# Gate block reordered on VectorE, merged branches split by chunk, and one wait moved in a gated-branch decoder step

### What does this kernel compute?

```python
z = h @ w_in                       # u, v, h, Bg, Cg, a, g and three gates
glu = ac * jax.nn.sigmoid(gc)
conv_out_c, _ = causal_dwconv(hist_c, glu, conv_c_w)
merged = (gates[:, :, 0] * (ya @ w_branch[0]) + gates[:, :, 1] * (yb @ w_branch[1])
          + gates[:, :, 2] * (yc @ w_branch[2]))
x = x + gate1 * (merged @ w_out)
...
idx = jnp.take_along_axis(cand_idx, pos, axis=-1)
g = jax.nn.softmax(best, axis=-1)
a = jax.nn.gelu(jnp.einsum('td,thkd->thk', xb, expert_u[idx]))
out = jnp.einsum('thk,thkd->td', g * a, expert_v[idx])
```

### What does the change do?

In the gate block VectorE now makes the `one_j` pair, then adds the gates of the group before (`take_gates`), and makes `one_i` last; GpSimd starts on `one_j_ready`. In the third branch, ScalarE and VectorE split chunks 0 to 3 of `merged` in the step of branch tile 10, chunks 4 and 5 in that of tile 11, and 6 and 7 after it; TensorE runs the first two tiles of the output projection side by side over these three groups. In branches two and three both products of a step are multiplied by their gates before either is added to `merged`. The wait for `glu_ready` stands behind the first Bg product.

```diff
+                def merged_hi(ks):
+                    for k in ks:
+                        act.wait_ge(merged_ready, l * KC + (k + 1))
+                        act.copy(a_hi[:, k * T:(k + 1) * T], merged[:, k, :]).then_inc(mhi_ready, 1)
...
+                            if b == 2 and q >= 2:
+                                merged_hi(range(4) if q == 2 else range(4, 6))
                             act.wait_ge(prod, l * NM + (m + 2))
...
-                for k in range(KC):
-                    act.wait_ge(merged_ready, l * KC + (k + 1))
-                    own.link(act.copy(a_hi[:, k * T:(k + 1) * T], merged[:, k, :]))
-                    act.sem_inc(mhi_ready, 1)
+                merged_hi(range(6, KC))
...
+                def merged_lo(ks):
+                    for k in ks:
+                        dve.wait_ge(mhi_ready, l * KC + (k + 1))
+                        tt(a_lo[:, k * T:(k + 1) * T], merged[:, k, :], a_hi[:, k * T:(k + 1) * T].bitcast(F32), ALU.subtract
+                           ).then_inc(mlo_ready, 1)
...
+                            if b == 2 and q >= 2:
+                                merged_lo(range(4) if q == 2 else range(4, 6))
...
                                 release(m)
-                                if b:
-                                    own.link(tt(merged[:, d, :], merged[:, d, :], sig[:, d % 4, :], ALU.add))
+                                if b == 0:
+                                    dve.sem_inc(sig_used, 1)
+                            for d in (2 * q, 2 * q + 1) if b else ():
+                                own.link(tt(merged[:, d, :], merged[:, d, :], sig[:, d % 4, :], ALU.add))
                                 dve.sem_inc(sig_used, 1)
                                 if b == 2:
                                     dve.sem_inc(merged_ready, 1)
...
-                for k in range(KC):
-                    dve.wait_ge(mhi_ready, l * KC + (k + 1))
-                    own.link(tt(a_lo[:, k * T:(k + 1) * T], merged[:, k, :], a_hi[:, k * T:(k + 1) * T].bitcast(F32), ALU.subtract))
-                dve.sem_inc(merged_split, 1)
+                merged_lo(range(6, KC))
...
+                def one_hot_j(n):
 
                     dve.wait_ge(g_prod, l * NSUB + (n + 1))
-                    own.do(tt(one_i[:, n % 2], iota_b, of(rt[:, 0]), ALU.is_equal))
-                    own.link(tt(one_j[:, n % 2, 1], iota_b, of(rt[:, 1]), ALU.is_equal))
-                    own.link(tt(one_j[:, n % 2, 0], one_j[:, n % 2, 1].bitcast(F32), of(g_hi[:, :].bitcast(F32)), ALU.mult))
+                    own.link(tt(one_j[:, n % 2, 1], iota_b, of_group(rt[:, 1], n), ALU.is_equal))
+                    own.link(tt(one_j[:, n % 2, 0], one_j[:, n % 2, 1].bitcast(F32), of_group(g_hi[:, :].bitcast(F32), n), ALU.mult))
+                    dve.sem_inc(one_j_ready, 1)
+
+                def one_hot_i(n):
+
+                    own.link(tt(one_i[:, n % 2], iota_b, of_group(rt[:, 0], n), ALU.is_equal))
                     dve.sem_inc(one_ready, 1)
...
                     if G_FROM <= block < G_END - 1:
-                        one_hots(block - G_FROM + 1)
+                        one_hot_j(block - G_FROM + 1)
                     if G_FROM < block <= G_END:
                         take_gates(block - G_FROM - 1)
+                    if G_FROM <= block < G_END - 1:
+                        one_hot_i(block - G_FROM + 1)
                     split(l, T_EU + 4 + block, block % 4)
...
-                pe.wait_ge(glu_ready, l + 1)
                 for s in range(4):
                     weights(l, T_BB + s)
                     buffer(l, (T_BB - 4 + s) // 2, s % 2)
                     product(s % 2, s, chunk)
+                    if s == 0:
+                        pe.wait_ge(glu_ready, l + 1)
                     ada_step(l, T_BB + s)
...
-                pe.wait_ge(merged_split, l + 1)
+                for ks in (range(4), range(4, 6), range(6, KC)):
+                    for s in range(2):
+                        if ks[0] == 0:
+                            weights(l, T_O + s)
+                            buffer(l, G_O // 2, s)
+                        for k in ks:
+                            pe.wait_ge(mlo_ready, l * KC + k + 1)
+                            mm = both([pg[:, s, h, 0:HT] for h in range(2)], (w_hi[:, s, k, :], w_lo[:, s, k, :]),
+                                      [chunk(k, h) for h in range(2)], k == 0, k == KC - 1)
+                        if ks[-1] == KC - 1:
+                            mm.then_inc(prod, 1)
                 for k in range(KC):
-                    weights(l, T_O + k)
-                    buffer(l, G_O // 2 + k // 2, k % 2)
-                    product(k % 2, k % 4, chunk)
+                    if k >= 2:
+                        weights(l, T_O + k)
+                        buffer(l, G_O // 2 + k // 2, k % 2)
+                        product(k % 2, k % 4, chunk)
                     ada_step(l, T_O + k)
```

More of the change, by code:

```diff
@@ L362, in build @@
         c_sum, c_cent, c_sq, c_sqsum, c_std, c_norm = (sem(n) for n in ("c_sum", "c_cent", "c_sq", "c_sqsum", "c_std", "c_norm"))
-        merged_ready, mhi_ready, merged_split = sem("merged_ready"), sem("mhi_ready"), sem("merged_split")
+        merged_ready, mhi_ready, mlo_ready = sem("merged_ready"), sem("mhi_ready"), sem("mlo_ready")
         x_mid, x_upd, x_smp = sem("x_mid"), sem("x_upd"), sem("x_smp")
@@ L370, in build @@
         g_out = [sem("g_out0"), sem("g_out1")]
-        ghi_of_picks, one_lo_ready, gate_hi_taken = sem("ghi_of_picks"), sem("one_lo_ready"), sem("gate_hi_taken")
+        ghi_of_picks, one_j_ready, one_lo_ready, gate_hi_taken = (sem(n) for n in ("ghi_of_picks", "one_j_ready", "one_lo_ready", "gate_hi_taken"))
         at_ready = sem("at_ready")
@@ L579, in one_lo @@
                 def one_lo(n):
-                    pool.wait_ge(one_ready, l * NSUB + (n + 1))
+                    pool.wait_ge(one_j_ready, l * NSUB + (n + 1))
                     g = g_lo[:, n * GS:(n + 1) * GS].unsqueeze(2).to_broadcast([P, GS, P])
@@ L1378, in _, with of_group @@
                 iota_b = iota_f[:, :].unsqueeze(1).to_broadcast([P, GS, P])
-                def one_hots(n):
-                    def of(t):
-                        return t[:, n * GS:(n + 1) * GS].unsqueeze(2).to_broadcast([P, GS, P])
+                def of_group(t, n):
+                    return t[:, n * GS:(n + 1) * GS].unsqueeze(2).to_broadcast([P, GS, P])
+                def one_hot_j(n):
                     dve.wait_ge(g_prod, l * NSUB + (n + 1))
-                    own.do(tt(one_i[:, n % 2], iota_b, of(rt[:, 0]), ALU.is_equal))
-                    own.link(tt(one_j[:, n % 2, 1], iota_b, of(rt[:, 1]), ALU.is_equal))
-                    own.link(tt(one_j[:, n % 2, 0], one_j[:, n % 2, 1].bitcast(F32), of(g_hi[:, :].bitcast(F32)), ALU.mult))
+                    own.link(tt(one_j[:, n % 2, 1], iota_b, of_group(rt[:, 1], n), ALU.is_equal))
[3 more added lines that the diff above has]
+                    own.link(tt(one_i[:, n % 2], iota_b, of_group(rt[:, 0], n), ALU.is_equal))
                     dve.sem_inc(one_ready, 1)
@@ L1437, in _ @@
                         dve.sem_inc(passed, 1)
-                        one_hots(0)
+                        one_hot_j(0)
+                        one_hot_i(0)
                     if block == NBLK - 5:
```

### What did one profiled run look like?

How to read it: one execution, slowest core, us unless ns; L and a number is a source line. 1 busy time by engine, 2 the same in 40 slices (tenths; PEclk the granted TensorE clock), 3 DMA queues, 4 the chain that set the end, 5 groups by cost and what they waited for, 6 DMA issues and landing times.

```text
span 4259.9 us, 76449 instructions
## 1 busy us (share of the span) xinstructions
PE 4050.8 (95%) x29632; PEld 3922.0 (92%) x29632; DVE 2862.9 (67%) x4503; ACT 1344.2 (32%) x1887; POOL 1020.7 (24%) x807
## 2 busy tenths in 40 slices
PE   7999999999999999999999999899999999999998
PEld 3898989999899999999989899899999989999998
DVE  2268438977777736787753774598677776377786
ACT  2222323333333333333332123333333333233332
POOL 0054000000122205555300820000002221255551
PEclk9999999999999999999999999999999999999999
DMA  4443332454455667999933432225445566699995
GB/s 170 134 115 125 104 104 76 121 163 141 130 166 170 177 193 280 349 347 347 335 120 111 110 114 80 75 84 166 142 135 154 162 176 176 207 344 346 352 347 191
DMA packets 418213, 781.81 MB, mean 184 GB/s; under 512 B 151185, under 2 KB 274449, under 8 KB 417345
## 3 DMA queue, kind: packets, MB, share of 16 engines
q1 hardware_dynamic: 176640, 441.70, 31.8%
q10 hardware_dynamic: 194240, 196.10, 14.6%
q0 software_dynamic: 47104, 141.00, 9.3%
HBM read 655.79 MB, written 122.88 MB: 183 GB/s over the span
## 4 chain that ended last, share of the span: by engine, by line
PE 82%; DVE 11%; ACT 3%; issue 2%; DMA 1%; DVEq 0%; ACTq 0%; SPq 0%
PE pg L1487 16%; PE pg L1490 16%; PE pg L1488 16%; PE pm L1787 4%; PE pm L1789 4%; PE pm L1788 4%; PE pg L1789 4%; PE pg L1788 4%; PE pg L1787 4%; PE pm L1539 3%; DVE w_lo L980 2%; DVE ys L1166 2%; PE pm L1739 1%; DVE one_j L1388 1%; DVE gate_buf L1394 1%
## 5 line engine op out<-in xcount | busy, mean ns | idle before, releaser
L1487 PE MATMUL pg<-a_hi,w_hi 128*128 128x260 f32 x6400 | 1694.1, 286 | 54.2 <-DVEq L1249 16.6
L1488 PE MATMUL pg<-a_lo,w_hi 128*128 128x260 f32 x6400 | 1675.7, 283 | 2.2 <-issue 2.2
L980 DVE TENSOR_TENSOR w_lo<-raw,w_hi 128x1024 fp32r<-128x1024 f32 x688 | 855.9, 1246 | 1017.6 <-ACT w_hi L884 603.2
L1490 PE MATMUL pg<-a_hi,w_lo 128*128 128x260 f32 x6400 | 1295.1, 284 | 0.0
L1487 PEld LDWEIGHTS pg<-a_hi,w_hi 128*128 128x128 f32 x6400 | 1216.6, 190 | 70.7 <-issue 42.4
L1488 PEld LDWEIGHTS pg<-a_lo,w_hi 128*128 128x128 f32 x6400 | 1213.4, 190 | 2.3 <-issue 1.9
L1490 PEld LDWEIGHTS pg<-a_hi,w_lo 128*128 128x128 f32 x6400 | 992.9, 190 | 0.1
L884 ACT CAST w_hi<-raw 128x1024 fp32r<-128x1024 f32 x500 | 525.5, 1051 | 801.9 <-PE pg L1789 616.0
L620 ACT ACTIVATE hid<-pg 128x260 f32<-128x260 f32 x512 | 170.6, 385 | 986.0 <-PE pg L1490 985.5
L572 POOL DMA_INDIRECT rows<-stream,at_v x256 | 282.2, 1102 | 785.2 <-DVE acc_tok L1417 318.3
L582 POOL TENSOR_TENSOR one_j<-one_j,g_lo 128x896 fp32r<-128x896 f32 x112 | 189.7, 1694 | 1116.0 <-DVEq L1389 1116.0
(11 more groups left out here) (237 smaller groups left out, 5842.6 us busy)
## 6 DMA issues: line engine op xcount, KB each, us to landing
raw<-stream SPq DMA_DIRECT2D x688, 512.0 KB
hidden_dram<-hid SPq DMA_DIRECT2D x256, 196.0 KB, 3.6
gate_dram<-gate_buf ACTq DMA_DIRECT2D x28, 1792.0 KB, 11.1
hid_in<-hidden_dram ACTq DMA_DIRECT2D x64, 784.0 KB
gate_in<-gate_dram ACTq DMA_DIRECT2D x64, 784.0 KB
ada_raw<-stream ACTq DMA_DIRECT2D x76, 512.0 KB, 3.3
hid_tok<-hid SPq DMA_DIRECT2D x256, 64.0 KB, 3.5
rows<-stream,at_v POOLq DMA_INDIRECT x256
```

The costliest lines, as they stand in the source:

```text
L980: tt(ring(False, s), raw[:, s], ring(True, s).bitcast(F32), ALU.subtract).then_inc(lo_ready, 1)
L1487: pe.matmul(outs[h], w[0], a[h][0], start=first, stop=False)
L1488: pe.matmul(outs[h], w[0], a[h][1], start=False, stop=False)
L1490: mm = pe.matmul(outs[h], w[1], a[h][0], start=False, stop=last)
```

### How long did it take before?

| what | before |
|---|---|
| median time | 4244.01 us (4242.43 to 4244.93, 3 runs) |
| profiled execution, time / span | 4261.75 us / 4259.9 us |
| PE busy | 4050.8 us (95%) |
| DVE busy | 2862.9 us (67%) |
| ACT busy | 1344.2 us (32%) |
| chain that ended last | PE 82%, DVE 11%, ACT 3% |

### What was predicted before the run?

The prediction took TensorE, busy 95% of the span, to bound the kernel; 51 us (gate block), 19 us (merged split) and 5 us (GLU) sum to 75 us: 4244 - 75 = about 4169; predicted 4170 us, 8 in 10 between 4150 and 4192.

### What happened to the run time?

New time over old: 0.9819, so faster.

The changed kernel takes 4166.53 us (median of 5 runs, 4165.68 to 4167.99) against 4244.01 us before: ratio 0.9819, 95% interval 0.9807 to 0.983, or 72 to 82 us less. The prediction was 4170 us, from a sum of 75 us.

A forecast was written before the change was run, and what follows sets the result against it.

The forecast's parts named there:

- three places: TensorE's waits for VectorE: 66.2 us in the gate block, 16.6 at the merged split, 6.8 at the GLU.
- Gate block: Moving the add ahead of one_i takes 0.8 to 0.9 us off each of 62 TensorE waits: 51 us.
- the add's new place: In the gate block, one_i behind the add: add ends about 1.0 us earlier, nothing new lands on the path.
- The way to be slower: GpSimd's earlier low one-hot stretches add and one_i, about 0.5 us in each of 112 blocks: 4276 us; any slowdown over 0.2%: 0.03.
- Merged split: Before the output projection: the 16.6 us wait goes, slow matmuls behind it too, less new buffer waits; net 19 us.
- those pairs: Output projection matmul pairs at 0.64 us instead of 0.40 behind the wait, costing 2.4 us a layer, about 5 in all.
- the microsecond a layer: VectorE splits chunks 0 to 3 ahead of the gate multiplication freeing a buffer: up to 1 us new wait a layer.
- GLU: First Bg product, about 5.7 us, covers each layer's 3.4 us wait; VectorE partly bounds the next stage: 5 of 6.8 us kept.

### Why the time fell, and what the prediction had right

**Main cause.** The changed kernel is 77.5 us faster because TensorE, which bounds it, no longer stands for VectorE in the gate block and at the merged split. The gate block is the larger part: with its reordering alone (GpSimd's earlier start included) the kernel took 4191.69 us against 4248.61 us, and TensorE's wait for the gate add fell from 66.2 to 15.7 us. The merged split alone gave 20 us (13 to 26), the moved GLU wait alone 2 to 9 us. That is some 83 us when added up, against 77.5 us together; the intervals overlap.

**What bounds.** The prediction said that TensorE bounds the kernel and stands still for VectorE in three places. This was right: in the changed kernel the waits at all three fell by 74 us together (to 15.6, 0 and 0 us), and TensorE's busy time is nearly unchanged.

**Gate block: right size, half of the reason.** The prediction took 51 us from moving the add ahead of one_i: the add ends 1.0 us earlier, and about 0.27 us of each wait stays. The waits fell by 50.6 us, and most of those left are of 0.18 to 0.27 us. But its step that the add's new place does this, with one_i (the second one-hot tile) and the weight split behind it adding nothing to the path, failed as a reason: with the add in its new place and only GpSimd's start put back behind one_i, the kernel took 4243.1 us and had no gain, and by its trace the gate block was 17.4 us slower than in the kernel before. With GpSimd early and the add put back behind one_i it took 4374 us. The gain needs both edits, since what counts is which VectorE operation runs beside GpSimd's low one-hot, an operation of 1.68 us that reads SBUF:

| VectorE operation beside GpSimd's | alone | beside | kernel |
|---|---|---|---|
| gate add (reads PSUM and SBUF) | 1.09 us | 1.09 us | before (4244 us), changed (4167 us) |
| one_i (two operands from SBUF) | 1.08 us | 2.62 us | add put last, GpSimd early: 4374 us |
| weight split w_lo (two from SBUF) | 1.23 us | 2.57 us | add first, GpSimd late: 4243 us |

The last two kernels also hold the other edits, which alone gave 20 and 2 to 9 us. In the changed kernel the add stands beside GpSimd for most of its 1.68 us, and one_i loses only 0.30 us, in a place where nothing waits for it; the weight split takes 1.22 to 1.23 us in all its blocks. One_i is where VectorE's 43 us of additional busy time went for the most part: it took 156.4 us in all, and 123.1 us before. The Trainium skill, page "SBUF — State Buffer", section "Who interferes with whom", says that a VectorE instruction with two SBUF inputs contends with a GpSimd instruction that reads SBUF, and that one with at most one SBUF input, outside the 2-port perf modes, does not. All three rows of the table agree with it (1.09, 2.62 and 2.57 us).

**The way to be slower.** The prediction feared that GpSimd, started earlier, stretches both the add and one_i and delays the weight split, for 4276 us. The add is not stretched at all; the stretched one_i has time. The fear was of the right neighbour but the wrong order: it comes true where one_i stands ahead of the add, and then at 4374 us.

**Merged split: right in the net.** Predicted 19 us net, measured 20 us alone (13 to 26); by the trace of the changed kernel 10.4 and 9.1 us in the two layers. The wait is gone, and so are the matmul pairs of 0.64 us behind it. Two terms were each about 1 us too large, and cancel: those pairs, put at 2.4 us a layer, had cost 2.4 us in layer 1 but 1.4 us in layer 2; and the microsecond a layer that was set against the gain, for chunks split ahead of a buffer release, came to 0.8 us in all (one wait of 0.83 us in layer 2, none in layer 1).

**GLU: the sum about right, the way not shown.** The prediction counted 5 of the 6.8 us as kept, because VectorE bounds part of the branch stage that follows; the moved wait alone gave 2 to 9 us. The reason given for the loss did not show in that kernel: TensorE waited 18.3 us for VectorE's buffer releases, against 18.9 us before. By its trace layer 1 gave back 3.3 us in the branches for 3.0 gained, most of it as a slower pace at a lower granted clock, which two kernels without this edit show as well; in layer 2 2.7 of 7.6 us were given back, to a wait of 2.8 us for a load, and the 7.6 us were 3.4 us of wait, about 3.0 us of matmuls at a lower granted clock behind it (0.68 over 10 us) and 1.2 us that belong to an earlier stand in the trace of the kernel before. In the changed kernel the waits for buffer releases did grow, to 23.8 us, and the branches give back more, 6.2 and 3.9 us: 1.9 and 3.0 us of longer waits, the rest slower pace. The regrouped adds, an edit the prediction did not count, lengthen one of these waits from 2.57 to 3.40 us; with the adds put back the branches give back only 1.2 and 0.9 us, but the pace that differs there can't be tied to the adds by one trace, and by time the two kernels can't be told apart (0.9811 and 0.9819 of the kernel before).

So that the total of 75 us came so near the 77.5 us is partly luck. The largest term's reason held only together with an edit that the prediction had down as a risk, and smaller errors of about 1 us cancelled.

### What carries over to other kernels?

Where VectorE and GpSimd both work in a tight loop, ask for each GpSimd operation which VectorE operation it will start beside, and put there one that reads PSUM, or one that nothing waits for; here GpSimd's start behind one operation more cost 77 us (4243.1 against 4166.53 us), and one_i ahead of the add about 205 us. To shorten a wait, look for what the waiting engine needs last and do it ahead of what is needed only in the next round. Before reading a difference of two traces as the change's, hold the profiled execution against the median: here 16.6 us of it belonged to one execution. A gain of a few us in one stage is no proof either, as long as the granted clock in it differs between traces.

### What did the runs show of the hardware that was not expected?

- A VectorE tensor_tensor on two float32 operands in SBUF that starts just after a GpSimd tensor_tensor of 1.68 us (0.01 and 0.20 us after) is held by most of it: 2.62 us instead of 1.08 (128x896), and 2.57 us instead of 1.23 (128x1024). In these cases the GpSimd operation was not lengthened (1.68 to 1.69 us). The VectorE operation with one operand in PSUM was not lengthened either (1.09 us in every arrangement).
- It can go the other way. In 2 of the changed kernel's 112 blocks, one_i and GpSimd's operation start together: there one_i takes its 1.09 us and GpSimd 2.64 us instead of 1.68.

```profile
1103.65 1.09 DVE L1404 TENSOR_TENSOR one_i<-iota_f,rt 128x896 fp32r<-128x896 f32 x1
```

```profile
1103.65 2.64 POOL L582 TENSOR_TENSOR one_j<-one_j,g_lo 128x896 fp32r<-128x896 f32 x1 [250.38 <-DVEq L1400]
```

- Started 1.25 us after GpSimd, the same one_i takes 1.38 us: it ends about 1 us after GpSimd does, as if held until then.
- Behind one and the same wait of 3.4 us, TensorE's granted clock over the next 10 us was anything from 0.68 to 1.00 in six places of three kernels. Where the wait was gone it was 1.00 in both layers.
- One execution that stood longer at both starts of the down products took 16.6 us more; no other trace of the study shows it. In layer 2 a weight load had landed late; why is left open, as is the cause in layer 1.
